# A two-stage layer kernel on eight cores: keys turned by transposing DMAs, and new orders of loads, squares and banks

## The diff under test

Five parts. (1) The keys of a job are turned by one transposing DMA from the SyncE queue (khat to kts, three buffers of each); job_keysT on PE and keys_copy on VectorE go away. The third buffers lie in gate_bc, whose load moves to the start of stage C. (2) The squares of a prep are taken four jobs ahead of its transposes, not three, and the transposes begin one job later. The loads of later preps are issued between the keys' DMAs, at the jobs of load_at. (3) adaLN pieces and the tiles of the first prep alternate in the queue. (4) The backward gate's weights are loaded as two halves, one of them into hTp[0]. (5) The values have two PSUM banks in stage P (2 and 3), and stage C's ring has five banks; its bank 4 waits for the first copy of the states.

```diff
         junk = sb(stP, "junk", [128, D], BF16)
-        khat = [sb(stP, f"khat{i}", [128, 512], BF16) for i in range(3)]
+        khat = [sb(stP, f"khat{i}", [128, 512], BF16) for i in range(2)]
         kts = [sb(stP, f"kts{i}", [128, 4, 128], BF16) for i in range(2)]
-        vt2 = sb(stP, "vt2", [128, 4, 128], BF16)
...
+        gb16 = gate_bc[:].bitcast(BF16)
+        vt2 = gb16[:, 0:512].rearrange("p (a b) -> p a b", b=128)
+        khat.append(gb16[:, 512:1024])
+        kts.append(gb16[:, 1024:1536].rearrange("p (a b) -> p a b", b=128))
...
         ones512 = W[:, 3076:3332].bitcast(BF16)
-        vt = [W[:, 3332 + 256 * i:3588 + 256 * i].bitcast(BF16).rearrange("p (a b) -> p a b", b=128) for i in range(2)] + [vt2[:]]
-        wzb = W[:, 4 * D:8 * D].bitcast(BF16).rearrange("p (h j c) -> p h j c", h=NH, j=KD)
+        vt = [W[:, 3332 + 256 * i:3588 + 256 * i].bitcast(BF16).rearrange("p (a b) -> p a b", b=128) for i in range(2)] + [vt2]
...
+        wzb_sb = [W[:, 6 * D:8 * D].bitcast(BF16), hTp[0][:].rearrange("p j t -> p (j t)")]
+        wzb = [w.rearrange("p (h j c) -> p h j c", h=4, j=KD) for w in wzb_sb]
...
         set_of = {0: [0, 1, 2, 3], 1: [4, 5, 6, 7], 2: [8, 9, 10, 11], 3: [0, 1, 2, 3], 4: [4, 5, 6, 7], 5: [8, 9, 10, 11],
-                  6: [0, 1, 2, 3], 7: [4, 5], 8: [6, 7, 0, 1]}
+                  6: [0, 1, 2, 3], 7: [4, 5], 8: [6, 7, 8, 9]}
...
-        xT_at = {p: 2 + 4 * (p - 1) if p < 8 else 28 for p in range(1, NPREP)}
-        sq_at = {}
-        for p in range(1, NPREP):
-            sq_at[p] = [xT_at[p] - 3 + i // 2 for i in range(prep_tiles[p])]
-        sq_at[7] = [xT_at[7] - 3] * 2
-        sq_at[8] = [25, 25, 27, 27]
+        xT_at = {p: 3 + 4 * (p - 1) if p < 8 else 29 for p in range(1, NPREP)}
+        xT_per = {p: 2 if p < 7 else 4 if p == 7 else 3 for p in range(1, NPREP)}
+        sq_at = {p: [xT_at[p] - 4 + i // 2 for i in range(prep_tiles[p])] for p in range(1, NPREP)}
...
+        load_at = {3: 1, 4: 6, 5: 10, 6: 14, 7: 18, 8: 22}
...
             for p in range(1, NPREP):
-                per = 4 if preps[p][0] == "ctx" else 2
-                out += [(p, j) for j in range(KD) if xT_at[p] + j // per == n]
+                out += [(p, j) for j in range(KD) if xT_at[p] + j // xT_per[p] == n]
...
             load_ss(2)
+            load_ss(3)
             load_xt(0)
-            load_ss(3)
+            load_ss(4)
+            load_xt(1)
+            load_ss(5)
             e.dma_start(out=lbl[:].rearrange("p a b c -> p (a b c)"), in_=lbl_d[:, :]).then_inc(S["d_lbl"], 16)
-            e.dma_start(out=onw[:], in_=onw_d[:, :]).then_inc(S["d_misc"], 16)
-            e.dma_start(out=convw[:].rearrange("p a b -> p (a b)"), in_=convw_d[:, :]).then_inc(S["d_misc"], 16)
...
             e.dma_start(out=badafm[:], in_=badafm_d[:, :]).then_inc(S["d_misc"], 16)
-            load_xt(1)
             load_xt(2)
+            load_ss(6)
             load_xt(3)
-            for c in range(4, KD):
-                load_ss(c)
-            e.dma_start(out=gate_bc[:], in_=badag_d[:, :]).then_inc(S["d_gb"], 16)
-            for xi in range(4, NT):
-                load_xt(xi)
...
-        def job_keysT(e, n):
-            h, d, hT, N, k, own = jobs[n]
-            tb = pb[3][:, :].bitcast(BF16)
-            e.wait_ge(S["v_kh"], n + 1)
-            if n > 0:
-                e.wait_ge(S["v_kt"], n)
-            for i in range(N // 128):
-                tr = e.transpose(out=tb[:, i * 128:(i + 1) * 128], in_=khat[n % 3][:, i * 128:(i + 1) * 128], identity=ident_b[:])
-            tr.then_inc(S["p_kT"], 1)
+            load_ss(7)
+            for p in (1, 2):
+                for i in range(4):
+                    load_xt(tile0[p] + i)
+            e.dma_start(out=onw[:], in_=onw_d[:, :]).then_inc(S["d_misc2"], 16)
+            e.dma_start(out=convw[:].rearrange("p a b -> p (a b)"), in_=convw_d[:, :]).then_inc(S["d_misc2"], 16)
+            for n in range(NJ):
+                N = jobs[n][3]
+                e.wait_ge(S["v_kh"], n + 1)
+                if n >= 3:
+                    e.wait_ge(S["p_P"], n - 2)
+                e.dma_start(out=kts[n % 3][:, 0:N // 128, :], in_=khat[n % 3][:, 0:N], transpose=True).then_inc(S[f"d_kP{n % 3}"], 16)
+                for p in load_at:
+                    if load_at[p] == n:
+                        for i in range(prep_tiles[p]):
+                            load_xt(tile0[p] + i)
...
             h, d, hT, N, k, own = jobs[n]
-            e.wait_ge(S["v_kt"], n + 1)
+            e.wait_ge(S[f"d_kP{n % 3}"], 16 * (n // 3 + 1))
...
                 closes = i == N // 128 - 1 and k == NBP and h % 4 == 3
-                mm = e.matmul(bank[:, (h % 4) * 128:(h % 4 + 1) * 128], lhsT=kts[n % 2][:, i, :], rhs=vt[vidx(n) % 3][:, i, :],
+                mm = e.matmul(bank[:, (h % 4) * 128:(h % 4 + 1) * 128], lhsT=kts[n % 3][:, i, :], rhs=vt[vidx(n) % 3][:, i, :],
...
                     e.wait_ge(S["v_ev"], 4 * NPREP)
-                    e.wait_ge(S["d_zb"], 16)
+                if d == 1 and h % 4 == 0:
+                    e.wait_ge(S[f"d_zb{h // 4}"], 16)
...
                         e.wait_ge(S["a_ev" if j % 2 == 0 else "v_ev"], j // 2 + 1)
-                    mm = e.matmul(pb[n % 2][:, 0:N], lhsT=wpa[:, h, 0, j, :] if d == 0 else wzb[:, h, j, :], rhs=hT[:, j, 0:N],
+                    mm = e.matmul(pb[n % 2][:, 0:N], lhsT=wpa[:, h, 0, j, :] if d == 0 else wzb[h // 4][:, h % 4, j, :], rhs=hT[:, j, 0:N],
...
                 if own:
-                    if vidx(n) > 0:
-                        e.wait_ge(S["v_v"], vidx(n))
+                    if vidx(n) > 1:
+                        e.wait_ge(S["v_v"], vidx(n) - 1)
...
                         for j in range(KD):
-                            mm = e.matmul(pb[2][:, i * 128:(i + 1) * 128], lhsT=hT[:, j, i * 128:(i + 1) * 128],
+                            mm = e.matmul(pb[2 + vidx(n) % 2][:, i * 128:(i + 1) * 128], lhsT=hT[:, j, i * 128:(i + 1) * 128],
...
                     mm.then_inc(S["p_v"], 1)
-                if n >= 2:
-                    job_keysT(e, n - 2)
...
-            def keys_copy(n):
-                N = jobs[n][3]
-                e.wait_ge(S["p_kT"], n + 1)
-                if n >= 2:
-                    e.wait_ge(S["p_P"], n - 1)
-                e.tensor_copy(out=kts[n % 2][:, 0:N // 128, :],
-                              in_=pb[3][:, :].bitcast(BF16)[:, 0:N].rearrange("p (a b) -> p a b", b=128)).then_inc(S["v_kt"], 1)
...
                 if n >= 3:
-                    e.wait_ge(S["p_kT"], n - 2)
+                    e.wait_ge(S[f"d_kP{n % 3}"], 16 * (n // 3))
...
                 e.tensor_copy(out=mrow[:, g * 512:(g + 1) * 512], in_=pb[2 + g][0:2, :]).then_inc(S["v_row"], 1)
-            e.wait_ge(S["d_misc"], 64)
+            e.wait_ge(S["d_misc"], 32)
...
                 h, d, hT, N, k, own = jobs[n]
-                if n >= 3:
-                    keys_copy(n - 3)
...
                         e.wait_ge(S["p_P"], last_job(i - 3) + 1)
-                    e.tensor_copy(out=vt[i % 3][:, 0:N // 128, :], in_=pb[2][:, 0:N].rearrange("p (a b) -> p a b", b=128)).then_inc(S["v_v"], 1)
-            keys_copy(NJ - 3)
+                    e.tensor_copy(out=vt[i % 3][:, 0:N // 128, :], in_=pb[2 + i % 2][:, 0:N].rearrange("p (a b) -> p a b", b=128)).then_inc(S["v_v"], 1)
...
             keys(NJ - 1)
-            keys_copy(NJ - 2)
-            keys_copy(NJ - 1)
...
                     load_pa(n + 3)
-                if n == xT_at[PREP_W] + 5:
+                if n == 24:
                     e.wait_ge(S["p_xT"], KD * (PREP_W + 1))
-                    e.dma_start(out=W[:, 4 * D:8 * D].bitcast(BF16), in_=wzb_d[:, :], max_dma_last_dim=4096).then_inc(S["d_zb"], 16)
+                    e.wait_ge(S["p_z"], n)
+                    e.wait_ge(S["p_v"], n)
+                    for g in range(2):
+                        e.dma_start(out=wzb_sb[g], in_=wzb_d[:, 4 * D * g:4 * D * (g + 1)], max_dma_last_dim=4096).then_inc(S[f"d_zb{g}"], 16)
...
         rs = sb(es, "rs", [128, 512])
-        PRJ = pb[0:4]
-        KT = pb[4][:, :].bitcast(BF16)
+        PRJ = pb[0:5]
...
         def bank_of(kind, i):
-            return PRJ[ring_at[(kind, i)] % 4]
+            return PRJ[ring_at[(kind, i)] % 5]
...
             r = ring_at[(kind, i)]
-            if r >= 4:
-                was, idx = ring[r - 4]
+            if r == 4:
+                e.wait_ge(S["v_S"], 1)
+            if r >= 5:
+                was, idx = ring[r - 5]
                 e.wait_ge(S[freed_by[was]], idx + 1)
-            return PRJ[r % 4]
+            return PRJ[r % 5]
...
                 e.wait_ge(S["d_ktG"], 16 * (t + 1))
+                e.wait_ge(S["a_v"], unit_of(t) + 1)
...
             job_outer(e, NJ - 3)
-            job_keysT(e, NJ - 2)
...
             job_outer(e, NJ - 2)
-            job_keysT(e, NJ - 1)
...
                 P1, CV = n < U1, 0 <= m < U1
-                if s == 0:
-                    e.wait_ge(S["v_kt"], NJ)
```

(9 more changed lines are left out.)

## What the kernel has to compute

```python
shift, scale, gate = split(silu(c) @ w_ada + b_ada, 3)
h  = rmsnorm(x, norm_w) * (1 + scale) + shift          # the same for ctx with c_ctx
p  = h @ w_in
f  = lb + (1 - lb) * sigmoid(z)                        # per direction
S_t = diag(f_t) S_{t-1} + (1 - f_t) v_t^T              # start state from ctx
o_t = S_t^T q_t                                        # forward and backward, summed
y  = concat(hgrn_out(o), bg * conv3(cg * h_cv) * silu(gate_cv)) @ w_out
out = rmsnorm(x + gate * y, final_norm_w)
```

## Baseline

| | before |
|---|---|
| median of 3 runs | 1007.65 us (1003.02 to 1125.46) |
| profiled execution's own time | 1001.74 us |
| its span, slowest core | 1000.7 us |
| busy PE / VectorE / ScalarE / GpSimd | 93% / 67% / 56% / 40% |
| granted clock of the slowest core, mean | 0.974 |
| adaLN from 13.5 to 31.3 us: PE busy, DMA share | 10.46 of 17.80 us, 0.99 |
| adaLN from 31.3 to 48.0 us: PE busy, granted clock | 16.70 of 16.70 us, 0.97 |
| jobs over tokens, 97 to 245 us: PE busy, granted clock, DMA share | 129.67 of 148.00 us, 0.94, 0.47 |
| context jobs, 245 to 277 us: PE busy, VectorE busy | 29.97 and 26.38 of 32.00 us |
| stage C, 350 to 850 us: PE busy, granted clock | 497.56 of 500.00 us, 1.00 |

### Profiler output for the unedited kernel

How to read it: one execution, slowest core, us unless ns; L and a number is a source line. 1 busy time by engine, 2 the same in 40 slices (tenths; PEclk the granted TensorE clock), 3 DMA queues, 4 the chain that set the end, 5 groups by cost and what they waited for, 6 DMA issues and landing times.

```text
span 1000.7 us, 22191 instructions; the slowest of 8 cores (995.4 to 1000.7 us)
## 1 busy us (share of the span) xinstructions
PE 932.1 (93%) x6880; PEld 541.1 (54%) x6880; DVE 671.6 (67%) x1188; ACT 555.9 (56%) x920; POOL 400.1 (40%) x549
## 2 busy tenths in 40 slices
PE   6779999979989999999999999999999999799996
PEld 1157777757745545555555555555555555344442
DVE  0046766656865668888888888888888888534533
ACT  1266766673455546666766666666666666312222
POOL 0223222320013236455464555546455464434342
PEclk9889999998999999999999999999999999899999
DMA  8997265390050015216025134043043035624442
GB/s 259 288 238 164 86 134 132 54 169 2 2 173 7 7 22 79 39 22 111 13 36 92 18 61 68 17 65 59 18 70 54 17 65 90 142 85 142 144 148 105
DMA packets 63122, 87.47 MB, mean 87 GB/s; under 512 B 37536, under 2 KB 37536, under 8 KB 62112
## 3 DMA queue, kind: packets, MB, share of 16 engines
q1 hardware_dynamic: 48208, 56.69, 19.6%
q0 software_dynamic: 14800, 29.36, 18.4%
HBM read 98.62 MB, written 8.39 MB: 107 GB/s over the span
## 4 chain that ended last, share of the span: by engine, by line
PE 84%; POOL 4%; ACT 3%; DMA 3%; issue 2%; DVE 2%; SPq 1%; ACTq 0%; DVEq 0%; POOLq 0%
PE pb L639 44%; PE pb L780 11%; PE pb L748 6%; PE pb L321 5%; PE pb L303 4%; PE pb L254 2%; POOL s_xt L479 2%; PE pb L264 2%; DMA s_W<-w_ss 2%; PE pb L668 1%; PE pb L632 1%; DMA s_wpa<-w_pa 1%; ACT s_junk L337 1%; PE pb L657 1%; POOL s_W L479 1%
## 5 line engine op out<-in xcount | busy, mean ns | idle before, releaser
L639 PE MATMUL pb<-s_hT_own,s_wc 128*128 128x512 bf16 x1024 | 238.8, 381 | 1.8 <-DVE s_gate_bc L988 1.8
L639 PE MATMUL pb<-s_hT_own,s_wh 128*128 128x512 bf16 x1024 | 235.8, 379 | 0.0
L639 PEld LDWEIGHTS pb<-s_hT_own,s_wc 128*128 128x128 bf16 x1024 | 98.0, 98 | 109.8 <-issue 6.4
L639 PEld LDWEIGHTS pb<-s_hT_own,s_wh 128*128 128x128 bf16 x1024 | 97.7, 98 | 106.7
L1183 POOL TENSOR_SCALAR s_acc<-s_u,s_convw 128x512 f32<-128x512 f32 x32 | 22.9, 716 | 183.3 <-PE pb L692 170.3
L780 PE MATMUL pb<-s_hT_own,s_ymixT 128*128 128x512 bf16 x384 | 89.5, 382 | 2.0 <-POOL s_ymixT L1140 0.9
L321 PE MATMUL pb<-s_wpa,s_hTp 128*128 128x128 bf16 x1024 | 69.6, 232 | 0.0
L303 PE MATMUL pb<-s_hTp,s_wpa 128*128 128x512 bf16 x256 | 62.3, 387 | 7.2 <-DMA s_wpa<-w_pa 7.1
L1115 POOL TENSOR_SCALAR s_SpF<-s_UF,s_rF 128x128 bf16<-128x128 f32 x120 | 44.7, 373 | 58.4 <-DVE s_UF L926 55.9
L321 PEld LDWEIGHTS pb<-s_wpa,s_hTp 128*128 128x128 bf16 x1024 | 67.1, 105 | 1.2 <-issue 0.6
L748 PEld LDWEIGHTS pb<-s_wh,s_hT_own 128*128 128x128 bf16 x1024 | 60.9, 99 | 11.4 <-issue 4.1
(11 more groups left out here) (159 smaller groups left out, 1871.3 us busy)
## 6 DMA issues: line engine op xcount, KB each, us to landing
s_wh<-w_hd POOLq DMA_DIRECT2D x8, 1280.0 KB, 12.2
s_wc<-w_cv POOLq DMA_DIRECT2D x8, 1024.0 KB, 10.2
s_W<-w_ss SPq DMA_DIRECT2D x7, 1024.0 KB, 16.6
s_xt<-x_pre SPq DMA_DIRECT2D x12, 512.0 KB, 17.3
s_xt<-x_own SPq DMA_DIRECT2D x12, 512.0 KB, 7.8
s_wc<-x_own SPq DMA_DIRECT2D x11, 512.0 KB, 3.7
out<-s_wc SPq DMA_DIRECT2D x11, 512.0 KB, 2.6
s_wpa<-w_pa POOLq DMA_DIRECT2D x8, 512.0 KB, 11.6
```

Source lines behind the costliest of these rows:

```text
L639: mm = e.matmul(bank[:, :], lhsT=w[:, j, :], rhs=hT_own[:, b, j, :], start=(j == 0), stop=(j == KD - 1))
```

## On the chip

The edit cost 1.0% of the run time.

The changed kernel took 1013.83 us (median of 7 runs) beside 1003.78 us of the kernel before, measured again with it: a ratio of 1.0103, with an interval of 1.0071 to 1.0135. It is slower by 1%, where 970 us and a clear gain were forecast. Some executions take 4 to 14% longer, with a lower granted clock on the cores of a die (1152.33 us in one of the changed kernel), and all ratios here are of the others alone. In the profiled executions the cores' spans are 995.4 to 1000.7 us before and 999.4 to 1012.2 us after.

What follows compares the result with a forecast made beforehand. PE was taken to set the pace in the first 290 us and to fill stage C (497.56 of 500 us). Gains of about 43 us less 8 us charged left 35 us from about 1005: 970 us, between 956 and 988.

Steps and rivals of the forecast that it cites:

- the gains from the rest of the change: Gains forecast for scaled tokens, values' matmuls, adaLN pieces, job weights and the fifth bank, without the keys' transposes.
- the charge for the keys' DMAs: Before stage C: 8 us charged for new waits and slowed matmuls, as keys' DMAs queue behind token tiles.
- a slack of 7 us: The outer product leaves a keys' DMA about one and a half jobs, some 7 us; context jobs only about 3.
- its way to a loss: Every keys' DMA late, PE waiting about 1.5 us in 48 jobs, clock lowered: about 1030 us; slower had chance 0.03.
- its "within 2%": Whole kernel: the outcome of a time within 2% of the kernel before, given a chance of 0.11.
- Scaled tokens, 15 us: First 290 us: earlier squares and later transposes remove 15 of 17.3 us of PE's waits for scaled tokens.
- values at half pace, 8 to 10 us: Values' matmuls take 3.29 instead of 1.79 us after such waits; over seven preps 8 to 10 us goes.
- adaLN, 4 us: adaLN product: of PE's 14.7 us of waits for pieces, about 4 us is won by the new load order.
- Job weights, 3 us: First 290 us: token loads held back ease the 7.1 us wait for job weights by perhaps 3 us.
- The keys' transposes on PE, 9 us: Removing 0.22 us a job on PE, over 32 full and 16 half jobs, wins about 9 us.
- The fifth bank, 3 us: Start of stage C: the ring's fifth bank removes most of a 3.6 us wait, say 3 us.

Runs made afterwards that it cites:

- The best of the runs that kept them: The changed kernel with stage C's weights in pieces and token tiles one a job, backward gate's weights as two loads at job 24: 996.02 us, ratio 0.9903.

## Review

### Why the prediction was wrong

**The cause.** The kernel became slower by 1% because the keys turned by DMAs come late. On the slowest core PE waits 36.4 us for them (29.9 us as the mean of the cores), and its granted clock from 97 to 245 us falls from 0.94 to 0.91; with the transposes on PE it is 0.99. With the transposes back on PE and all else as changed, the kernel took 994.86 us beside 1002.56 of the kernel before (0.9928), where the change has 1.0103: the DMAs cost about 18 us (0.0175 of 1003). By stages, in the median core of the profiled executions, they cost 7.9 us in jobs 0 to 7, 8.5 in jobs 16 to 23 and 4.5 in jobs 24 to 31, and win 0.4 us in jobs 8 to 15.

The forecast was a gain of 35 us, and the kernel lost 10. Some 19 of these 45 us are the keys: 9 us won less 8 us charged were forecast, about 18 us lost were measured. The other 27 or so are the gains from the rest of the change: 34 us forecast, 7 us measured with the keys on PE. The keys turned the sign; the gains were the larger error. So two kinds of steps failed: the charge for the keys' DMAs, and the sizes of the gains, each taken below.

**The step that turned the sign** is the charge of 8 us for new waits and slowed matmuls of the keys' DMAs, where 18 us were lost. The prediction compared a key DMA of 2.4 us with token tiles of 7.8 us in the same queue, against a slack of 7 us, and left out of the charge the weights that GpSimd's queue loads at the same time, 1 to 3 MB at a go. Both neighbours were then shown apart. With the tiles issued one after each job's keys, keys that followed four tiles land in 2.4 to 2.5 us instead of 6.2 to 8.7, and the kernel took 1003.44 us (1.0008); job 2's, also among the job weights, fell from 21.8 to 13.0 us, and keys beside the later weights still took 11 to 13 us. With the weights in pieces of 256 KB those fell to 4.3 to 6.9 us. With both, jobs 8 to 31 took 128.3 us, as with the keys on PE (129.8 us), and the kernel 998.73 us (0.9967). The prediction did name this path, keys late behind tokens and weights, as its way to a loss, and gave slower by over 2% 3 chances in 100; the 1% measured falls under its "within 2%", which had 11. So its rival had the mechanism right and its size too large, and its chance was too small: each further head or chunk of weights is another collision, and the timeline of the kernel before shows when GpSimd issues them.

The lateness beside weights is not an order within one queue: job 13's keys, issued at 144.01 us with no tile before them since 132.35 us, took 13.8 us, and landed just after the head's weights beside them (0.2 to 1.2 us later on the eight cores). So a load on one queue delays a DMA on another. The key DMAs are many small packets: they added 22,031 to the profile's count (85,153 less 63,122), all under 512 B, which is about 550 for 512 tokens, or 34 on each of 16 engines. The Trainium skill ("DMA: Bandwidth & Descriptors", section "Queues, rings and completion order") says that "each SDMA engine round-robins between the queue rows it has work for, at *packet* granularity", and that one queue's descriptors are taken in order on an engine. The trace fits with both (13.8 us beside another queue's weights, 9.2 us behind its own queue's tiles), but the turns themselves, and whether the profile's packets are those that it means, no run here shows. That the keys land only when the load does leaves room for another account.

**Scaled tokens, 15 us, and values at half pace, 8 to 10 us.** The prediction took off the waits for scaled tokens and the slowed matmuls after each. The mechanism was right: the waits fell from 17.3 to 0.4 us. The size, 23 to 25 us, was too large. With the keys on PE, jobs 8 to 23 took 78.8 instead of 92.3 us, a gain of 13.5 us; the first eight and the last eight token jobs won nothing (49.0 to 48.8 us, 50.7 to 51.0 us). In the first eight, the waits for job weights grew as those for tokens went (7.2 to 8.7 us and 2.6 to 0 us, means of the cores). In the last eight, another wait took the place: 5.7 us for scaled tokens and 3.2 us for ScalarE's evictions became 8.7 us for evictions. The context's prep puts four transposed groups into one job, as before, the last block's now three instead of two, with two banks between PE and the evictions; the context's alone cost 6.2 us, held up by squares and table loads of 1.28 us each. The prediction took a wait to be gone for all seven preps without asking what stands next in each.

**adaLN, 4 us.** Job 0 starts at 51.8 instead of 51.6 us. The waits for pieces stay (13.6 instead of 14.7 us): the order changed, the bytes before the last piece did not. The prediction had said the latter and yet counted a gain. The table of the kernel before gives 0.97 as the granted clock from 31.3 to 48.0 us; that is the DMA share, and the clock there was 0.83.

**Job weights, 3 us.** Loads of later tokens held back were to ease these waits; they grew from 7.1 to 8.4 us.

**The keys' transposes on PE, 9 us.** Where the new keys come on time, in jobs 8 to 15 with the tiles loaded one a job, their removal is worth at most 0.9 us in eight jobs (38.5 against 39.4 us); in the context jobs it is worth nothing (31.3 with PE, 31.7 with DMAs): PE waits there 7.0 us for keys that land in 2.3 us.

**The fifth bank, 3 us.** It was won and given back. The first unit's values start 7.2 instead of 11.2 us after stage C's first matmul, but the second unit's follow 19.1 instead of 14.0 us later, so 1 us is lost. PE now waits for the first unit's keys, whose DMA stands behind 4.5 MB of the gate's bias and weights (the bias, 0.5 MB, was moved there by the change). With these keys issued first, the stretch shrank to 15.7 us, the gate's weights were late in their turn (waits of 4.4 to 8.3 us), and the kernel took 1021.53 us (1.0154).

What stays open: whether the keys' DMAs can win over PE at all here. The best of the runs that kept them, 996.02 us (0.9903, 0.9875 to 0.9931), cannot be told from the keys on PE (0.9928, 0.9903 to 0.9953), and the keys on PE were not run with the tiles one a job or the weights in pieces. Nor were they run with two banks for the values. How the 18 us divide between pure waiting and the lowered clock was not measured by itself.

### What to carry to other kernels

A small DMA that an engine waits for in every step must be priced by the largest load that can be under way beside it, on every queue, not by its median when alone: here 2.4 us became 9 to 14 us, about the time that the load itself still needed. List all queues' issues over the stretch first, and cut or spread the large loads before moving small, urgent work to the DMA. When a wait is taken off the books, look for what ends next in each place: of seven preps only about four paid. And count with the clock: after a wait for late keys PE ran at half its clock for 5 to 6 us.

### What the runs showed of the hardware

A transposing DMA of 128x512 bf16 within SBUF landed in 2.3 to 2.5 us alone, 4.2 to 4.4 us beside one 256 KB piece of weights, 6.2 to 8.7 us behind four 512 KB tiles of its own queue, 9 to 13 us beside loads of 1 MB and more of another queue, and 21.8 us among tiles and job weights together (medians of cores). Issued just after one load of another queue (the head's weights, job 13) it landed 0.2 to 1.2 us after that load on every core. Cutting a load into pieces is no gift either: a piece in every job added some 2 us to the keys of jobs 28 to 31. While token jobs followed, this cost nothing that shows; where the short context jobs followed, PE's longest wait for keys was 3.2 to 4.1 us instead of 1.9 us at most, on seven of eight cores the granted clock fell to 0.90 or 0.91 over the context jobs, and these took 4.9 us more.

After a wait of 8.6 us for keys PE ran at the lower level of its clock (granted 0.50 from 94.34 to 100.04 us), and after one of 3.4 us too (0.51 from 233.66 to 239.50 us, with the tiles one a job and the weights in pieces); on another core of that same run a wait of 3.4 us left it at 1.00. So a late operand can cost PE more than the wait, but does not always.
